# Router logits in four column groups, and layer norm with modulation in two passes with the modulated row first

### Which function is being tuned?

```python
mix = jnp.concatenate([o, cv], axis=-1) @ w_out
x = _layer_norm(ALPHA * x + g_a * mix, ln1_g, ln1_b)     # (x - mean) / sqrt(var + eps) * g + b
h = x * (1.0 + sc_f) + sh_f
scores = jax.nn.softmax(h @ w_router, axis=-1)           # w_router (1024, 16)
# group-limited top 2 of 16 experts from scores, then the experts on h,
# then x = _layer_norm(ALPHA * x + g_f * moe, ln2_g, ln2_b)
```

### Which lines change?

- The router product is turned round. Before, a token tile (128 columns) is loaded as weights and the 16 columns of the router stream. Now 32 columns of the router weight (16 of one block of 128 rows and 16 of the next, whose result is not used) are loaded into one of four column groups, and the tokens stream. The four groups hold the sums of two blocks of rows each, in bank 7.
- ScalarE copies these partial sums to SBUF, and a product with a stacked identity adds the four groups and turns the result back to tokens by experts.
- The router product starts on the first half of the transposed row when that half has been copied, and no longer waits for both.
- Six wide VectorE passes ahead of the first tile fold the layer norm's gain and bias into the modulation's scale and shift. The modulated row is then made in two passes straight from the residual sum; the normed row x is made in two passes behind it. A new semaphore says when x is written; the load that waited for the modulated row with its destination on the old operands has one more wait.
- Two small buffers are shared to make room.

```diff
@@ -210,7 +210,9 @@
         ones = sb("ones", [P, P])
         conv_mean = sb("conv_mean", [P, P])
         before = sb("before", [P, P])
-        w_router = sb("w_router_sb", [P, KD, EXPERTS])
+        w_router_wide = sb("w_router_sb", [P, (KD + 1) * EXPERTS])
+        w_router = w_router_wide[:, 0:KD * EXPERTS].rearrange("p (k e) -> p k e", k=KD)
+        group_sum = sb("group_sum", [P, EXPERTS])
         b_router = sb("b_router_sb", [P, EXPERTS])
         rope = sb("rope_sb", [P, TILES, 32])
         c_row = sb("c_row", [16, P])
@@ -218,9 +220,9 @@
         c_t = sb("c_t", [P, KD, 32])
         conv_w_row = sb("conv_w_row", [TAPS, CONV])
         state_row = sb("state_row", [STATE, CONV])
-        lam_prod = sb("lam_prod", [P, 2, HD])
         vec_row = sb("vec_row", [13, P])
         lam_qk = sb("lam_qk", [P, 4, HD])
+        lam_prod = lam_qk[:, 0::2, :]
         cols = sb("cols", [P, 320])
         eps = sb("eps", [P, 1])
         lam_e = sb("lam_e", [P, 6])
...
@@ -369,6 +376,7 @@
         pe_held = sem("pe_held")
         pool_held = sem("pool_held")
 
+        logit_part = [slot(0)[:, b * P:(b + 1) * P] for b in range(2)]
         n_setup = 5
         xt_per, pr_per, rope_per, qt_per, at_per = 2 * TILES, 3 * TILES, 2 * TILES, 2 * TILES + 2, TILES * HEADS
 
@@ -495,6 +503,7 @@
                 load_f(5, slice(0, 1))
                 sp.wait_ge(h_ready, TILES * (l + 1))
                 load_k(6, up_rows("w_gate", slice(1, 2)))
+                sp.wait_ge(x_ready, TILES * (l + 1))
                 load_k(7, up_rows("w_up", slice(1, 2)))
                 sp.wait_ge(h_out[0], 3 * LANDED * (l + 1))
                 sp.wait_ge(h_out[1], 2 * LANDED * (l + 1))
@@ -824,18 +833,27 @@
                         head_sqrt(i // 4 - 1)
 
 
-                for t in range(TILES + 2):
+                def leave_part(u):
+                    r = ROWS[ORDER[u]]
+                    act.wait_ge(part_mm, TILES * l + u + 1)
+                    if u >= 2:
+                        act.wait_ge(logit_mm, TILES * l + u - 1)
+                    A(logit_part[u % 2][:, 0:r], bank(7)[:, 0:r], ACT.Copy).then_inc(part_done, 1)
+
+                for t in range(TILES + 3):
+                    if t >= 3:
+                        leave_part(t - 3)
                     if t < TILES:
                         act.wait_ge(var_done, TILES * l + t + 1)
                         r = ROWS[ORDER[t]]
                         A(std[0:r, 0:1], mean_var[0:r, 1:2], ACT.Sqrt, bias=eps[0:r, :]).then_inc(std_done, 1)
-                    if t >= 2:
+                    if 2 <= t < TILES + 2:
                         u = t - 2
                         r = ROWS[ORDER[u]]
                         for hf in range(2):
                             act.wait_ge(route_t_mm, 2 * (TILES * l + u) + hf + 1)
                             if u >= 1:
-                                act.wait_ge(logit_mm, TILES * l + u)
+                                act.wait_ge(part_mm, TILES * l + u)
                             A(route_t[hf][:, :, 0:r],
                               bank(4 + hf).rearrange("p (k t) -> p k t", k=4)[:, :, 0:r], ACT.Copy).then_inc(route_t_done, 1)
                 act.wait_ge(logit_max, l + 1)
@@ -908,11 +926,15 @@
             dve.sem_inc(act_done, 1)
             seq(V.memset(mod_row[:, :, :], 0.0))
             seq(V.memset(c_t[:, :, :], 0.0))
+            V.memset(w_router_wide[:, KD * EXPERTS:], 0.0)
             seq(V.memset(reset[:, :, :], 1.0))
             seq(V.memset(reset[:, :, 0:1], 0.0))
             seq(V.memset(logits[:, :, :], 0.0))
             V.memset(cnt[:, 5, :], 1.0).then_inc(setup_dve, 1)
             dve.wait_ge(const_ready, 1)
+            seq(V.tensor_tensor(group_sum[:, :], ident[:, 0:EXPERTS], ident[:, 32:32 + EXPERTS], ALU.add))
+            seq(V.tensor_tensor(group_sum[:, :], group_sum[:, :], ident[:, 64:64 + EXPERTS], ALU.add))
+            V.tensor_tensor(group_sum[:, :], group_sum[:, :], ident[:, 96:96 + EXPERTS], ALU.add).then_inc(sum_ready, 1)
             seq(V.tensor_copy(token_f[:, :], token_i[:, :]))
             seq(V.tensor_scalar(quarter_i[:, :], token_i[:, 0:1], TILE.bit_length() - 1, None, ALU.arith_shift_right))
             seq(V.tensor_copy(quarter[:, :], quarter_i[:, :]))
...
@@ -1087,6 +1109,16 @@
 
                 dve.wait_ge(bc1_in, 4 * LANDED * (l + 1))
                 dve.wait_ge(v_out, TILES * LANDED * (l + 1))
+                dve.wait_ge(bcf_in, 4 * LANDED * (l + 1))
+                for s in range(2):
+                    V.scalar_tensor_tensor(out=norm_row[:, s, :], in0=scale_bc[:, s, :], scalar=1.0, in1=ln_b_bc,
+                                           op0=ALU.add, op1=ALU.mult).then_inc(scale_ready, 1)
+                for s in range(2):
+                    dve.wait_ge(scale_ready, 4 * l + s + 1)
+                    V.tensor_tensor(shift_bc[:, s, :], norm_row[:, s, :], shift_bc[:, s, :], ALU.add)
+                    V.scalar_tensor_tensor(out=scale_bc[:, s, :], in0=scale_bc[:, s, :], scalar=1.0, in1=ln_g_bc,
+                                           op0=ALU.add, op1=ALU.mult).then_inc(scale_ready, 1)
+                dve.wait_ge(scale_ready, 4 * (l + 1))
                 for n, t in enumerate(ORDER):
                     r, b, s = ROWS[t], n % 2, t // 4
                     dve.wait_ge(mixout_mm, TILES * l + n + 1)
@@ -1103,20 +1135,20 @@
                     seq(V.scalar_tensor_tensor(out=row, in0=x[0:r, t, :], scalar=ALPHA, in1=row, op0=ALU.mult, op1=ALU.add))
                     statistics(mean_var[0:r, :], row, r).then_inc(var_done, 1)
                     dve.wait_ge(var_done, TILES * l + n + 1)
-                    seq(V.scalar_tensor_tensor(out=row, in0=row, scalar=mean_var[0:r, 0:1], in1=ln_g_bc[0:r, :],
+                    if n >= 2:
+                        dve.wait_ge(route_t_mm, 2 * (TILES * l + n - 1))
+                        dve.wait_ge(h_out[b], LANDED * (3 * l + n // 2 if b == 0 else 2 * l + n // 2))
+                    seq(V.scalar_tensor_tensor(out=h_row[0:r, b, :], in0=row, scalar=mean_var[0:r, 0:1], in1=scale_bc[0:r, s, :],
                                                op0=ALU.subtract, op1=ALU.mult))
                     dve.wait_ge(std_done, TILES * l + n + 1)
                     seq(V.reciprocal(std[0:r, 1:2], std[0:r, 0:1]))
-                    seq(V.scalar_tensor_tensor(out=x[0:r, t, :], in0=row, scalar=std[0:r, 1:2], in1=ln_b_bc[0:r, :],
-                                               op0=ALU.mult, op1=ALU.add))
-                    if n == 0:
-                        dve.wait_ge(bcf_in, 4 * LANDED * (l + 1))
-                    if n >= 2:
-                        dve.wait_ge(route_t_mm, 2 * (TILES * l + n - 1))
-                        dve.wait_ge(h_out[b], LANDED * (3 * l + n // 2 if b == 0 else 2 * l + n // 2))
-                    seq(V.scalar_tensor_tensor(out=h_row[0:r, b, :], in0=scale_bc[0:r, s, :], scalar=1.0, in1=x[0:r, t, :],
-                                               op0=ALU.add, op1=ALU.mult))
-                    V.tensor_tensor(h_row[0:r, b, :], h_row[0:r, b, :], shift_bc[0:r, s, :], ALU.add).then_inc(h_ready, 1)
+                    V.scalar_tensor_tensor(out=h_row[0:r, b, :], in0=h_row[0:r, b, :], scalar=std[0:r, 1:2], in1=shift_bc[0:r, s, :],
+                                           op0=ALU.mult, op1=ALU.add).then_inc(h_ready, 1)
+                    seq(V.scalar_tensor_tensor(out=row, in0=row, scalar=mean_var[0:r, 0:1], in1=ln_g_bc[0:r, :],
+                                               op0=ALU.subtract, op1=ALU.mult))
+                    V.scalar_tensor_tensor(out=x[0:r, t, :], in0=row, scalar=std[0:r, 1:2], in1=ln_b_bc[0:r, :],
+                                           op0=ALU.mult, op1=ALU.add).then_inc(x_ready, 1)
+                    dve.wait_ge(x_ready, TILES * l + n + 1)
 
 
                 dve.wait_ge(logit_mm, TILES * (l + 1))
@@ -1502,6 +1534,7 @@
 
                 if l == 0:
                     pe.wait_ge(setup_in, n_setup * LANDED)
+                    pe.wait_ge(sum_ready, 1)
                 for i in range(3 * TILES):
                     if i <= 2 * TILES:
                         project(i)
@@ -1607,6 +1640,12 @@
                 weights(1)
                 weights(2)
                 pe.wait_ge(conv_t_done, 4 * (l + 1))
+                def logits_of(at):
+                    u = ORDER[at - 3]
+                    pe.wait_ge(part_done, TILES * l + at - 2)
+                    mm(bank(6)[0:ROWS[u], u * EXPERTS:(u + 1) * EXPERTS], logit_part[(at - 3) % 2][:, 0:ROWS[u]], group_sum[:, :],
+                       start=True, stop=True).then_inc(logit_mm, 1)
+
                 for at in range(TILES + 3):
                     t = at
                     if t < TILES:
@@ -1628,11 +1667,15 @@
                         ins.then_inc(mixout_mm, 1)
                     if at >= 3:
                         u = ORDER[at - 3]
-                        pe.wait_ge(route_t_done, 2 * (TILES * l + at - 2))
```

(23 more changed lines are left out.)

### Where does the old version spend its time?

How to read it: one execution, slowest core, us unless ns; L and a number is a source line. 1 busy time by engine, 2 the same in 40 slices (tenths; PEclk the granted TensorE clock), 3 DMA queues, 4 the chain that set the end, 5 groups by cost and what they waited for, 6 DMA issues and landing times.

```text
span 1575.6 us, 31557 instructions
## 1 busy us (share of the span) xinstructions
PE 1268.6 (81%) x12203; PEld 710.3 (45%) x12203; DVE 700.3 (44%) x1481; ACT 369.6 (23%) x967; POOL 161.4 (10%) x254
## 2 busy tenths in 40 slices
PE   3899988779539998998579999777972998887764
PEld 1454544434425755555145445344451555445431
DVE  1389625637532222222458982463655221111218
ACT  0200134610102323233120012562010232222220
POOL 0000000100012211211200000001001211102110
PEclk8799998979669999999789999896975999999987
DMA  9976120141468989979777441006035986993973
GB/s 337 327 277 240 64 84 14 39 185 40 180 235 314 361 313 367 395 301 407 268 272 261 149 150 59 38 14 217 27 141 226 366 312 237 406 410 116 362 300 110
DMA packets 114342, 351.49 MB, mean 223 GB/s; under 512 B 8926, under 2 KB 9352, under 8 KB 114238
## 3 DMA queue, kind: packets, MB, share of 16 engines
q1 hardware_dynamic: 95406, 290.80, 48.4%
q0 software_dynamic: 14272, 46.85, 8.3%
q10 hardware_dynamic: 4560, 12.46, 2.3%
HBM read 320.80 MB, written 29.28 MB: 222 GB/s over the span
## 4 chain that ended last, share of the span: by engine, by line
PE 54%; DVE 20%; DMA 10%; ACT 6%; issue 4%; SPq 3%; DVEq 2%; ACTq 2%; POOLq 0%; POOL 0%
PE pair L1674 16%; PE pair L1468 11%; PE pair L1621 7%; PE pair L1686 6%; DVE reg_m L1004 3%; DVE ring L1004 3%; ACT reg_m L858 2%; DMA reg_m<-h_scratch,slot_now 2%; PE pair L1455 2%; PE pair L1633 1%; DMA reg_w<-in_w_ada 1%; SPq L414 1%; PE pair L1570 1%; DMA y_scratch<-reg_m 1%; PE pair L1540 1%
## 5 line engine op out<-in xcount | busy, mean ns | idle before, releaser
L1674 PE MATMUL pair<-ring,reg_m 128*32 128x256 f32 x4672 | 268.2, 387 | 27.4 <-DVE reg_m L1318 23.5
L1674 PEld LDWEIGHTS pair<-ring,reg_m 128*32 128x32 f32 x4672 | 161.5, 112 | 130.4 <-issue 48.8
L1325 DVE TENSOR_TENSOR reg_m<-reg_m,pair 128x128 f32<-128x128 f32 x95 | 27.4, 288 | 377.6 <-ACT reg_m L850 377.6
L1468 PE MATMUL pair<-ring,reg_w 128*128 128x512 f32 x384 | 182.6, 624 | 5.5 <-DVE ring L972 5.5
L858 ACT ACTIVATE reg_m<-pair 32x256 f32<-32x256 f32 x380 | 142.9, 376 | 182.4 <-PE pair L1686 130.8
L1686 PE MATMUL pair<-ring,reg_m 128*32 128x256 f32 x2336 | 134.9, 379 | 23.8 <-DVE reg_m L1329 21.4
L1455 PE MATMUL pair<-reg_w,ring 128*128 128x512 f32 x256 | 117.4, 613 | 6.6 <-DMA ring<-in_w_in 4.3
L1468 PEld LDWEIGHTS pair<-ring,reg_w 128*128 128x128 f32 x384 | 73.2, 198 | 96.3 <-issue 94.5
L1621 PE MATMUL pair<-ring,reg_m 128*128 128x512 f32 x256 | 116.2, 616 | 0.0
L1686 PEld LDWEIGHTS pair<-ring,reg_m 128*32 128x32 f32 x2336 | 83.1, 110 | 69.9 <-issue 30.6
L1318 DVE STREAM_TRANSPOSE reg_m<-reg_m 128x256 f32<-128x256 f32 x95 | 58.3, 637 | 100.8 <-issue 60.2
(11 more groups left out here) (305 smaller groups left out, 1350.8 us busy)
## 6 DMA issues: line engine op xcount, KB each, us to landing
ring<-in_w_gate SPq DMA_DIRECT2D x18, 2048.0 KB, 8.2
ring<-in_w_up SPq DMA_DIRECT2D x18, 2048.0 KB, 13.6
ring<-in_w_down SPq DMA_DIRECT2D x18, 2048.0 KB, 11.9
reg_w<-in_w_gate SPq DMA_DIRECT2D x14, 2048.0 KB
reg_w<-in_w_up SPq DMA_DIRECT2D x14, 2048.0 KB
reg_w<-in_w_down SPq DMA_DIRECT2D x14, 2048.0 KB, 11.8
ring<-in_w_ada SPq DMA_DIRECT2D x12, 2048.0 KB, 10.8
ring<-in_w_in SPq DMA_DIRECT2D x10, 2048.0 KB, 8.8
```

The lines of the kernel that those rows point to most:

```text
L1325: V.tensor_tensor(act_row[b], silu_g[b], bank(b)[:, P:2 * P], ALU.mult).then_inc(act_done, 1)
L1468: return mm(out, rows, by_k(s)[:, k, :], **flags)
L1674: ins = mm(bank(b)[q * TILE:(q + 1) * TILE, 0:2 * P].rearrange("p (s c) -> p s c", s=2), tok_t[b][:, k, :], both[:, :, c:c + P], start=(k ...
```

### How fast was the old version?

| | |
|---|---|
| time, median of 3 runs | 1574.88 us (1573.53 to 1580.21) |
| span of the profiled execution | 1575.6 us |
| TensorE busy | 1268.6 us (81%) |
| TensorE weight loads | 710.3 us (45%) |
| VectorE busy | 700.3 us (44%) |
| ScalarE busy | 369.6 us (23%) |
| chain that ended last | PE 54%, DVE 20%, DMA 10%, ACT 6%, issue 4% |

### What did the forecast say?

TensorE was taken to set the end; per layer, savings of 1.1, 2.3, 1.0 and 2.3 us less 1.4 given back net 5.3, less 0.3 of waits: 5 us, 10 in two layers. Predicted 1565 us, range 1560 to 1571.

### What happened to the run time?

Change in run time: -1.3%.

The changed kernel takes 1556.64 us (1555.55 to 1558.28) against 1575.74 us (1573.53 to 1580.21) before: a ratio of 0.9867, 95% interval 0.9848 to 0.9886. The profiled execution has a span of 1553.8 us, 21.8 less than before; PE is busy 1250.4 us (80%), DVE 714.6 us (46%), and the shares of the chain that ended last hardly moved (PE 54%, DVE 20%, DMA 11%, ACT 6%, issue 4%).

The account below looks back on a forecast made before the run.

Parts of the forecast that it names:

- TensorE's queue holds the end of this stage, and VectorE does not: Around the last output projection: TensorE is busy without a break until its last tile; VectorE idles 16.40 us before the first tile.
- the six preparation passes fit in idle time: Ahead of the first tile: six wide VectorE passes of 1.23 us each fit in VectorE's 16.40 us idle.
- the earlier modulated row only keeps pace with a faster TensorE: Before the last transposes: the row comes 2.5 us earlier, but TensorE's own queue sets their start, so almost no gain.
- The price of the new product: Router product in column groups: 16 instructions of half width take 1.0 to 1.4 us at the low clock, 0.7 in the projection.
- The saving ahead of the last projection: Router product ahead of the last output projection, 1.96 us before: estimated to save 1.1 us per layer.
- savings of 5.6 us: Three router products behind the last projection, 3.59, 1.89 and 3.59 us before: estimated to save 2.3, 1.0 and 2.3 us.
- 0.3 us of new waits: Per layer: some 0.3 us of waits that now show, taken off the net saving of 5.3 us.
- 1.4 was put for all of them: Given back per layer: about 0.3 us for each of three summing products, a last-tile ScalarE copy of 0.28 us, handoffs; 1.4 in all.
- all that follows shifts by the same amount: Behind the stage: everything moves up by the stage's saving, since the plan and the weight loads it releases start earlier.
- the expert loop might be held by its weights and swallow the gain: Expert loop: if its weight stream holds it, the earlier start turns into a wait; with the second condition, about 1573 us.
- the other half of that condition: Router products at the low clock: cold products are bound by load latency; with the expert-loop condition, about 1573 us.

### Why was the prediction right on the place and wrong on the size?

**The main cause** of the measured gain of 19 us (ratio 0.9867, 0.9848 to 0.9886) is TensorE's shorter queue of router products behind the last output projection. The time from the end of that projection to VectorE's first copy of the logits, called the tail here, fell from 18.8 to 12.5 us in each of the two layers, and the product ahead of the last projection from 1.96 us to 0.64 with 0.29 us for its sum, together 7.2 to 7.3 us a layer, where the forecast had 5. With the new router product alone, and the old vector passes, the kernel took 1558.6 us; with the new vector passes alone 1575.9 us, against 1576.4 us for the kernel before beside them. A second cause, some 4.3 us in the first layer, is an accident that the forecast did not have: one DMA issue by ScalarE, 3.76 us long before and 0.42 after. Eight small copies added to ScalarE's program in the kernel before made it short too (the kernel then took 1569.1 us), so it hangs on what stands ahead of it in that program and not on what the change computes.

**That TensorE's queue holds the end of this stage, and VectorE does not: right.** In the kernel before, the last modulated row was ready at 409.84 us and its transposes started at 412.76, when TensorE had come through its list. With the vector passes alone the tail stayed at 18.9 us.

**That the six preparation passes fit in idle time: right.** They run from 330.7 to 337.6 us, and VectorE then still waits 9.47 us for the first projection.

**That the earlier modulated row only keeps pace with a faster TensorE: right.** In the changed kernel the row is ready 0.9 us before TensorE asks for it; with the old order and the new router product TensorE waited 1.24 us for it, and the tail was 1.4 to 1.5 us longer in the traces (the times of the two kernels, 1558.6 and 1556.6 us, are not clearly apart). Two changes of which one is worth nothing alone are here worth something together.

**The price of the new product: right for one taken whole, wrong as a term of the sum.** The forecast took 1.0 to 1.4 us for 16 instructions at the low clock, from longer instructions of the same form in the expert loop (64 in 6.14 us, 96 ns each); a whole one measured 1.08 us. There was some luck in this: that row was not all at the low clock (granted 0.50 in its first 2.5 us, 0.64 in the mean of the rest), and where the clock was 0.50 throughout, 32 of them took 3.64 us, 114 ns each. The saving ahead of the last projection was put at 1.1 us, though 1.96 less the forecast's own 0.7 is 1.26; the product saved 1.32 and its sum gave back 0.29. But the forecast charged each of the three products behind the projection nearly in full, and counted all ScalarE copies as before. The chain of waits (start, us, what) shows what stays exposed. In the kernel before, its last part ahead of the logits reads (L839 is ScalarE's copy of the transposed row, L1633 the router product, L1645 the transposes):

```profile
410.51 0.39 ACT reg_w L839
410.94 1.89 PE pair L1633 x16
412.83 1.92 PE pair L1645 x8
414.77 0.61 ACT reg_w L839
415.42 3.61 PE pair L1633 x16
```

and in the changed kernel, for all three products (L857 is the copy of the transposed row, L1674 the router product, L1688 the transposes, L1646 the summing product, L841 the copy of the partial sums):

```profile
402.42 1.07 ACT reg_w L857 x2
403.54 0.43 PE pair L1674 x8
403.96 0.93 PE pair L1688 x8
404.89 0.54 PE pair L1646 x2
405.43 0.59 PE pair L1674 x16
406.01 1.90 PE pair L1688 x8
407.91 0.33 PE pair L1646 x2
408.24 1.06 PE pair L1674 x16
409.32 0.29 ACT ring L841
409.65 0.62 PE pair L1646 x2
```

The router products are 0.43 + 0.59 + 1.06 = 2.1 us of it, where the forecast left 3.5 (it took savings of 5.6 us off the 9.1 us of the three products before): half of the first runs under the copy of the other half, and the tile of 64 rows streams half as many columns. The two ScalarE copies of 0.39 and 0.61 us that stood between transposes and products before are off the chain, under the sums and the first halves; the forecast left them in and added 0.3 us of new waits. These are 1.4, 1.0 and 0.3 us, less 0.4 as the sums and the copy cost 1.8 in the tail where 1.4 was put for all of them: 2.3 us, which leads from the 5 us forecast to 7.3. Of this, the start on the first half is worth 0.7 to 1.0 us a layer: with a wait for both halves the tails were 13.5 and 13.3 us.

**That all that follows shifts by the same amount: wrong, by 4.3 us.** The distance to the kernel before grew at one place in the first layer's expert loop: from the first product of the loop to its fifth group of products it took 21.1 us before and 16.8 in the changed kernel. In the kernel before ScalarE's first store of a result tile took 3.76 us to issue, TensorE stood idle for 4.69 us, and its granted clock, 1.00 in the stretch before, was 0.50 behind the gap; the next 32 instructions took 3.64 us, against 1.93 for as many at a clock of 1.00:

```profile
463.60:473.90 10.30, 6.64 (x116) 3.54 (x108) 1.34 (x3) 1.78 (x5) 0.00 (x0) 1.00 0.77 286
473.90:480.70 6.80, 4.51 (x44) 2.46 (x48) 1.87 (x4) 1.02 (x3) 0.90 (x2) 0.50 1.03 411
```

(busy time of PE, PEld, DVE, ACT and POOL in two stretches of the kernel before, then the clock, the DMA share and GB/s). In the changed kernel the store took 0.42 us and the clock stayed at 1.00. It goes with what stands ahead of the store in ScalarE's program, not with the shorter stage: the kernel before with eight one-column copies added to that program in the first layer, and a tail as long as ever, lost the long issue and ran in 1569.1 us (ratio 0.9958, 0.9941 to 0.9974). In all six kernels traced (the two, those with one half of the change alone, the changed one waiting for both halves, and the padded one), the issue was long where ScalarE had 321 records ahead of it and short where it had 329. It was not the moment either: it began at 465.27 us with the new vector passes alone and was long, and at 465.08 us with the eight copies and was short. During the long issue the trace shows two transfers of the instruction queues among the weights (469.6 to 473.5 us of the kernel before; queue, kind: packets, MB, share of the engines):

```profile
q8 instruction: 1, 0.02, 1.7%
q14 instruction: 1, 0.01, 0.6%
```

The second, of 8 KB, began 1.8 and 2.0 us into the long issue in the two kernels in which it is long; in the four others no such transfer is found in the 5 us behind the start of the store. This fits an engine that waits for its own program; but which engine each transfer served, the trace does not say, so the waiting for code is a guess and not shown. The Trainium skill, "Runtime: NRT & Kernel Launch", section "Instruction fetch mechanics", says that a taken branch to a target outside of the window that is loaded has to wait for a DMA fetch of the page. The trace does not show this rule at work here: ScalarE's first recorded branch, that of the expert loop, starts at 473.49 us, behind the long issue. Why the issue took 3.76 us stays open.

**That the expert loop might be held by its weights and swallow the gain: it was not.** The DMA engines moved 411 GB/s at the head of the loop before (the second stretch above), so they were full there; but those loads are released by the routing plan and moved up with it (the first was issued at 430.86 us instead of 439.56), and the gain was still there at the end. Nor was a router product at the low clock held by its weight loads, the other half of that condition: in the changed kernel the loads were busy for 0.40 of the 1.08 us.

**What stays open.** The two causes add up to about 15.5 us (7.4 and 8.1 for the whole stages, from the first projection product to the first copy of the logits) and 4.3 us, against 19 measured with an interval of 18 to 24. Of the 8.1 us, 1.0 lies in projections that the change does not touch. The eight copies gained 7.3 us between medians, with an interval of 4.1 to 9.3; the head of the expert loop, from its first product to the fifth group, took 15.9 us with them, against 21.1 in the kernel before and 20.0 with the new vector passes alone, the other kernel with the long issue. So the issue accounts for some 4.0 to 5.2 us, and some 2 to 3 us of the 7.3 have no place in the traces; executions of the kernel before lie up to 8.5 us apart. Nor was the long issue put back into the changed kernel.

### What carries over to other kernels?

Where an in-order engine walks a chain of small products with copies between them, price each term by what stays exposed: a product that can start on the first half of its operand, and a copy that finds other work on the engine beside it, drop out of the sum. A product with few streamed columns (here 16) pays for its 128-column weight loads (busy for 3.48 of the 3.59 us of the last one before the change); turned round, with 32 weight columns in four column groups and the tokens streaming, it took 0.64 us and 0.29 us for the sum of the groups, against 1.96 us, at the high clock. Before a gain of a few us is credited to a change, look along the whole trace for an engine's issue that is many times its median: here eight added instructions removed such a stall, and a kernel that differs only in padding is the control.

### What did the runs show of the hardware?

- A router product of 16 recorded instructions with 128x128 weights and 16 streamed columns took 1.85 to 1.96 us at a granted clock of 1.00 and 3.59 us at 0.50; in four column groups 0.64 and 1.08 us. Ahead of the first of the last three products TensorE idles 2.96 us in the kernel before and 3.43 in the changed one; in the kernel before the clock was at 0.50 when that product began, in the changed kernel it was still 1.00 in the first layer (403 to 404 us) and the product took 0.91 us, where it took 1.14 in the second. That the swap of the two operands with column groups pays where the streamed side is narrow is also what the Trainium skill, "TensorEngine Tiling (Array Packing)", section "When to Use Tiling", says. The same page of the Trainium skill, section "Theoretical Speedup", gives up to four times for a dimension of at most 32; the factor here is 3.1 (1.96 to 0.64 us), and 2.1 with the summing product of 0.29 us.
- A DMA issue of ScalarE with a median of 0.32 us took 3.76 and 3.69 us, in the two kernels in which 321 of ScalarE's records preceded it, and 0.41 to 0.42 us with eight more ahead of it. With it the head of the loop took 21.1 and 20.0 us, without it 15.4 to 16.8; behind TensorE's gap of 4.69 us the granted clock was 0.50, behind the one of 1.27 us in the changed kernel 1.00.
